# Input by columns, turned before it is scaled; 1/rms applied at eviction; VectorE's order of low halves and Ada units; two waits moved

**Profile.** The page is one execution under the profiler, slowest core; times in us unless marked ns, Lnnn a source line. Parts: engine busy times, 40 slices in busy tenths (PEclk is TensorE's granted clock), DMA queues, the critical chain, the costliest instruction groups (busy, mean ns, idle before and its releaser), DMA issues.

```text
span 2226.1 us, 29755 instructions
## 1 busy us (share of the span) xinstructions
PE 2122.8 (95%) x9732; PEld 1750.2 (79%) x9732; DVE 1574.5 (71%) x2514; ACT 1087.5 (49%) x1682; POOL 11.6 (1%) x25
## 2 busy tenths in 40 slices
PE   6999999998999999979899999999999979999988
PEld 5888788887887878758687778888888868778866
DVE  5666777776879797867776677877766565556654
ACT  5444455444444444436543444544444365867732
POOL 0000000000000000000000000000000000000000
PEclk9999999999999999989899999999999989999999
DMA  6776678776766656646677777777764536433333
GB/s 275 290 280 240 234 272 322 289 280 252 277 253 237 230 226 253 228 178 231 233 279 279 282 280 291 286 284 288 272 224 177 189 132 227 173 131 149 135 132 132
DMA packets 92593, 524.38 MB, mean 236 GB/s; under 512 B 10304, under 2 KB 10432, under 8 KB 46304
## 3 DMA queue, kind: packets, MB, share of 16 engines
q1 hardware_dynamic: 89936, 510.64, 62.0%
q0 software_dynamic: 2032, 8.46, 1.1%
q10 hardware_dynamic: 544, 4.19, 0.5%
HBM read 519.06 MB, written 4.19 MB: 235 GB/s over the span
## 4 chain that ended last, share of the span: by engine, by line
PE 27%; DMA 11%; DVE 6%; issue 3%; ACT 3%; SPq 1%; DVEq 0%; ACTq 0%
PE bank L422 24%; DMA ada_raw<-ada_units 10%; DVE w_lo L1397 3%; PE bank L440 1%; ACT w_hi L823 1%; DVE ada_raw L1408 1%; DMA raw<-units 1%; SPq L320 1%; PE bank L760 0%; PE bank L758 0%; PE bank L456 0%; PE bank L658 0%; PE bank L462 0%; ACT rbuf L1164 0%; DVE xa_lo L1854 0%
## 5 line engine op out<-in xcount | busy, mean ns | idle before, releaser
L823 ACT ACTIVATE w_hi<-raw 128x1024 fp32r<-128x1024 f32 (+1 forms) x704 | 720.7, 1045 | 939.6 <-PE bank L422 514.9
L1397 DVE TENSOR_TENSOR w_lo<-raw,w_hi 128x1024 fp32r<-128x1024 f32 (+1 forms) x704 | 829.2, 1206 | 230.7 <-ACT w_hi L823 229.9
L422 PE MATMUL bank<-w_hi,xa_hi 128*128 128x512 f32 x1952 | 775.9, 397 | 17.3 <-DVE w_lo L1397 8.5
L422 PE MATMUL bank<-w_hi,xa_lo 128*128 128x512 f32 x1952 | 764.7, 392 | 0.0
L422 PE MATMUL bank<-w_lo,xa_hi 128*128 128x512 f32 x1952 | 764.5, 392 | 0.0
L422 PEld LDWEIGHTS bank<-w_hi,xa_hi 128*128 128x128 f32 x1952 | 369.9, 189 | 101.0 <-issue 13.3
L422 PEld LDWEIGHTS bank<-w_hi,xa_lo 128*128 128x128 f32 x1952 | 369.3, 189 | 78.5
L422 PEld LDWEIGHTS bank<-w_lo,xa_hi 128*128 128x128 f32 x1952 | 369.9, 190 | 74.6
L422 PE MATMUL bank<-w_hi,xb_hi 128*128 128x512 f32 (+2 forms) x864 | 336.5, 389 | 8.1 <-DVE rbuf L1534 3.6
L422 PE MATMUL bank<-w_hi,xb_lo 128*128 128x512 f32 (+2 forms) x864 | 329.7, 382 | 0.0
L422 PE MATMUL bank<-w_lo,xb_hi 128*128 128x512 f32 (+2 forms) x864 | 329.4, 381 | 0.0
(11 more groups left out here) (233 smaller groups left out, 1238.3 us busy)
## 6 DMA issues: line engine op xcount, KB each, us to landing
raw<-units SPq DMA_DIRECT2D x352, 1024.0 KB, 4.8
ada_raw<-ada_units SPq DMA_DIRECT2D x258, 512.0 KB, 5.6
rows<-ln_rows POOLq DMA_DIRECT2D x8, 512.0 KB, 4.7
res<-x SPq DMA_DIRECT2D x2, 1024.0 KB, 6.2
held<-res ACTq DMA_DIRECT2D x1, 2048.0 KB, 8.5
rows<-norm_row POOLq DMA_DIRECT2D x2, 1024.0 KB, 6.8
res<-held ACTq DMA_DIRECT2D x1, 2048.0 KB, 7.9
out<-res SPq DMA_DIRECT2D x4, 512.0 KB, 7.6
```

The lines of the kernel that those rows point to most:

```text
L422: last = pe.matmul(ps[t][:, 0:cols], l, r, start=c == 0 and k == 0, stop=c == CPU * units_of - 1 and k == 2)
L823: act.activation(half_of(w_hi, n0, i), half_of(raw, n0, i), ACT.Copy).then_inc(hi_done, 1)
L1397: dve.tensor_tensor(half_of(w_lo, n0, i), half_of(raw, n0, i), half_of(w_hi, n0, i), ALU.subtract)\
```

**Old kernel.**

- median of 3 runs: 2223.49 us (2221.62 to 2225.32)
- the profiled execution's own time: 2228.05 us
- its span: 2226.1 us
- TensorE matmul busy: 2122.8 us (95%)
- VectorE busy: 1574.5 us (71%)
- ScalarE busy: 1087.5 us (49%)
- DMA, mean over the span: 236 GB/s

**Task.**

```python
def first_block(x, norm_a, w_in_a, w_grp_a, scale_a, w_out_a, norm_kv, w_k, w_v, norm_b, w_in_b, ...):
    # layer of the first kind
    hdn = rmsnorm(x, norm_a[i])
    proj = hdn @ w_in_a[i]
    u, gate = proj[..., :E_A], proj[..., E_A:]
    pooled = multiscale_causal_pool(u)
    y = jnp.einsum('bsgc,gcd->bsgd', pooled, w_grp_a[i]).reshape(b, s, E_A) * scale_a[i]
    x = x + (y * jax.nn.silu(gate)) @ w_out_a[i]
    kv_in = rmsnorm(x, norm_kv)          # k and v of the shared attention
    ...
    # layer of the second kind
    hdn = rmsnorm(x, norm_b[i])
    proj = hdn @ w_in_b[i]
    ...

def ada_mod(c, w, b):                    # second block: shift, scale and gate of each layer
    return (jax.nn.silu(c) @ w + b)[:, None, :]
```

**Patch.** The input comes in four pieces of 512 columns instead of two row tiles, between halves of the first weight unit; the table of constants comes in two parts. The first turns read the raw input `res`, not the scaled rows. The squares and the root are made after the eight turns, and the evictions of `in_a` multiply by 1/rms. In VectorE's streams the low halves of a weight unit now stand before the Ada unit and the Ada units are taken two units later; two Ada units of zeros fall away. The turns of the last gated block move behind the first unit of `out_a`, and `in_b` no longer waits for two turn banks and for all four quarters of its rows before its first unit, but for one quarter before each unit.

```diff
@@ sync
-            sp.dma_start(tab[:], tables).then_inc(tab_in, 16)
-            for t in range(NT):
-                sp.dma_start(res[:, t, :], x[t * P:(t + 1) * P, :]).then_inc(x_in[t], 16)
+            def load_x(i):
+                sp.dma_start(res[:, :, i * NB:(i + 1) * NB], x.rearrange("(t p) n -> p t n", p=P)[:, :, i * NB:(i + 1) * NB])\
+                    .then_inc(x_in[i], 16)
+            sp.dma_start(tab[:, 0:P], tables[:, 0:P]).then_inc(tab_in, 16)
             sp.dma_start(vec[:], vectors).then_inc(vec_in, 16)
...
-            for n in range(2):
+            load_x(0)
+            sp.dma_start(raw[0][:, 0:HALF], units[0][:, 0:HALF]).then_inc(first_in, 16)
+            load_x(1)
+            sp.dma_start(raw[0][:, HALF:], units[0][:, HALF:]).then_inc(raw_in[0], 16)
+            load_x(2)
+            load_unit(1)
+            load_x(3)
+            sp.dma_start(tab[:, P:], tables[:, P:]).then_inc(tab_in, 16)
+            for n in range(2, 4):
                 load_unit(n)
-            sp.dma_start(pool_tab, pools).then_inc(pool_in, 16)
             for m in range(2):
                 load_ada(m)
-            with Loop(sp, UNIT0["grp"] // 2) as j:
+            sp.dma_start(pool_tab, pools).then_inc(pool_in, 16)
+            for n in range(4, 6):
+                load_unit(n)
+            for m in range(2, 4):
+                load_ada(m)
+            with Loop(sp, UNIT0["grp"] // 2 - 1) as j:
                 for i in range(2):
-                    load_unit(2 + i, 2, j)
-                    load_ada(2 + i, 2, j)
-            n0, m0 = UNIT0["grp"] + 2, UNIT0["grp"] + 2
+                    load_unit(6 + i, 2, j)
+                    load_ada(4 + i, 2, j)
+            n0, m0 = UNIT0["grp"] + 4, UNIT0["grp"] + 2
@@ tensor
                 for g in {0: (2,), 1: (3,), 2: (4, 5), 3: (6, 7)}.get(i, ()):
+                    if src is res:
+                        pe.wait_ge(x_in[g // 2], 16)
                     turn(g0 + g, tiles(src, 2 * P * g))
...
-            pe.wait_ge(rows_begun, 1)
+            pe.wait_ge(x_in[0], 16)
             for g in range(2):
-                turn(TURN0["xa"] + g, tiles(side, 2 * P * g))
-            pe.wait_ge(xn_ready, 1)
+                turn(TURN0["xa"] + g, tiles(res, 2 * P * g))
...
-            b0 = BLOCK0["grp"] + 3
-            pe.wait_ge(bank_free[b0 % 2], read_out(b0))
-            for i in range(2):
-                turn(TURN0["ya"] + 6 + i, tiles(ubuf, 2 * P * i))
+            def turn_last_gated(q):
+                if q == 0:
+                    b0 = BLOCK0["grp"] + 3
+                    pe.wait_ge(bank_free[b0 % 2], read_out(b0))
+                    for i in range(2):
+                        turn(TURN0["ya"] + 6 + i, tiles(ubuf, 2 * P * i))
...
-            for g in (TURN0["q"] - 2, TURN0["q"] - 1):
-                pe.wait_ge(turn_free[g % 2], g // 2 + 2)
...
-            pe.wait_ge(xa_ready, 4)
+            def await_rows(q):
+                pe.wait_ge(xa_ready, q + 1)
             for b in range(4):
-                product("in_b", b, xa, then=lambda q: set_step(4 * b + q, 0, False))
+                product("in_b", b, xa, then=lambda q: set_step(4 * b + q, 0, False), before=None if b else await_rows)
@@ scalar
-            for t in range(NT):
-                act.wait_ge(x_in[t], 16)
-                steps.did(act.activation(side[:, t, :], res[:, t, :], ACT.Square, accum_out=stat[:, t:t + 1]))
-            steps.wait()
-            act.activation(stat[:, 2:4], stat[:, 0:2], ACT.Sqrt, scale=1.0 / D, bias=eps).then_inc(rms_ready, 1)
-            split_hi(0)
...
+            act.wait_ge(vec_in, 16)
+            for g in range(8):
                 hi_of(TURN0["xa"] + g, lambda cc: chunk(xa, 2 * g + cc), lambda cc: v("norm_a", 2 * g + cc))
+                if g < 2:
+                    first_hi(g)
+                elif g in (3, 5, 7):
+                    split_hi(UNIT0["in_a"] + g // 2)
+            act.wait_ge(c_in, 16)
+            act.activation(silu_row[:], silu_row[:], ACT.Silu).then_inc(c_ready, 1)
+            split_hi(UNIT0["in_a"] + 4)
+            for t in range(NT):
+                steps.did(act.activation(side[:, t, :], res[:, t, :], ACT.Square, accum_out=stat[:, t:t + 1]))
+            split_hi(UNIT0["in_a"] + 5)
...
-                    act.activation(ubuf[:, t, :], ps[t][:], ACT.Copy).then_inc(bank_free[par], 1)
+                    act.activation(ubuf[:, t, :], ps[t][:], ACT.Copy, scale=stat[:, 4 + t:5 + t]).then_inc(bank_free[par], 1)
@@ vector
                 for q in range(skip, units_of):
+                    split_lo(n0 + 2 + q, us, j)
                     if ada is not None:
-                        add_ada(ada + 2 + q, ms, j)
-                    split_lo(n0 + 2 + q, us, j)
+                        add_ada(ada + q, ms, j)
...
-            residual_rows(1)
-            split_lo(0)
...
+            for g in range(8):
                 lo_of(TURN0["xa"] + g, xa, 2 * g, HI0["xa"] + g + 1, lambda cc: v("norm_a", 2 * g + cc))
+                if g < 2:
+                    first_lo(g)
+                elif g in (3, 5, 7):
+                    split_lo(UNIT0["in_a"] + g // 2)
+            dve.wait_ge(c_ready, 1)
+            add_ada(0)
+            split_lo(UNIT0["in_a"] + 4)
+            add_ada(1)
+            split_lo(UNIT0["in_a"] + 5)
+            dve.wait_ge(rms_ready, 1)
+            dve.reciprocal(stat[:, 4:6], stat[:, 2:4]).then_inc(inv_ready, 1)
+            for m in range(2, 4):
+                add_ada(m)
```

More of the change, by code:

```diff
@@ L129 @@
 ADA_BLOCKS = (3 * D + 2 * D + 3 * D) // NB
-ADA_UNITS = ADA_BLOCKS * 8 + 2
+ADA_UNITS = ADA_BLOCKS * 8
 ADA0 = {"in_a": 0, "out_a": 4, "kv": 6, "in_b": 10, "out_b": 18, "in_v": 20, "in_uz": 24}
@@ L267, in build @@
         turn_bank, small_bank = banks[4:6], banks[6:8]
-        x_in = [sem(f"x_in{t}") for t in range(NT)]
+        x_in, first_in = [sem(f"x_in{i}") for i in range(4)], sem("first_in")
         tab_in, vec_in, mask_in, pool_in = (sem(n) for n in ("tab_in", "vec_in", "mask_in", "pool_in"))
@@ L363, in _ @@
         def _(pool):
-            pool.wait_ge(rows_begun, 1)
+            pool.wait_ge(lo_done, 4)
             pool.dma_start(silu_row[:], c_row.to_broadcast([P, D])).then_inc(c_in, 16)
@@ L387, in turn_ahead @@
                 for g in {0: (2,), 1: (3,), 2: (4, 5), 3: (6, 7)}.get(i, ()):
+                    if src is res:
+                        pe.wait_ge(x_in[g // 2], 16)
                     turn(g0 + g, tiles(src, 2 * P * g))
             def product(name, b, X, units_of=4, cols=NB, bs=0, us=0, j=0, first_group=None, chunk0=0, ahead=None,
-                        qs=None, n0=None, then=None, b0=None, split=None):
+                        qs=None, n0=None, then=None, b0=None, split=None, before=None):
                 b0 = BLOCK0[name] + b if b0 is None else b0
@@ L402, in product @@
                     slot = n % 2
+                    if before is not None:
+                        before(q)
                     for cc in range(CPU):
@@ L474, in _ @@
             pe.wait_ge(tab_in, 16)
-            pe.wait_ge(rows_begun, 1)
+            pe.wait_ge(x_in[0], 16)
             for g in range(2):
-                turn(TURN0["xa"] + g, tiles(side, 2 * P * g))
-            pe.wait_ge(xn_ready, 1)
+                turn(TURN0["xa"] + g, tiles(res, 2 * P * g))
             def in_a(j, first):
                 product("in_a", 0, xa, bs=2, us=8, j=j, first_group=TURN0["xa"] if first else None,
-                        ahead=(TURN0["xa"], side) if first else None)
+                        ahead=(TURN0["xa"], res) if first else None)
                 product("in_a", 1, xa, bs=2, us=8, j=j)
@@ L487, in in_a @@
                     pe.wait_ge(pool_in, 16)
+                    pe.wait_ge(tab_in, 32)
                 pe.wait_ge(bank_free[BLOCK0["in_a"] % 2], 4 + 2 * j)
@@ L528, in _ @@
                 product("out_a", b, xa, first_group=None if b else TURN0["ya"],
-                        then=lambda q: turn_residual(2 * b - 2 + q) if b and q < 2 else None)
+                        then=turn_last_gated if b == 0 else lambda q: turn_residual(2 * b - 2 + q) if q < 2 else None)
             def kv(j, first):
@@ L681, in _ @@
                             turn(g0 + 8 + 2 * b + i, tiles(vmix, D + (2 * b + i) * 2 * P))
-            pe.wait_ge(rows_begun, 2)
+            pe.wait_ge(rows_begun, 1)
             for g in range(2):
                 turn(TURN0["xq"] + g, tiles(side, 2 * P * g))
-            pe.wait_ge(xn_ready, 2)
+            pe.wait_ge(xn_ready, 1)
             for b in range(2):
@@ L697, in latents @@
                 if q == 0:
-                    pe.wait_ge(xn_ready, 3)
+                    pe.wait_ge(xn_ready, 2)
                     for i in range(2):
@@ L701, in latents @@
                 elif q == 2:
+                    pe.wait_ge(xn_ready, 3)
+                    turn(TURN0["kr"], [(t * P, small[:, 384 + t * RD:384 + (t + 1) * RD]) for t in range(NT)])
```

(102 more changed lines are left out.)

**Predicted.** The prediction took TensorE to bound almost the whole kernel, losing time where it stands still or runs at the low clock. Its terms, 11 + 5 + 8 + 2.5 = 26.5 us, took 2223.5 to 2197 us, range 2188 to 2207.

**Effect.** The edit saved 1.4% of the run time.

| | before | after |
|---|---|---|
| median | 2223.80 us (2221.62 to 2225.32, 4 runs) | 2191.22 us (2188.51 to 2193.60, 4 runs) |
| ratio after to before | | 0.9862, 95% interval 0.9844 to 0.9881 |
| span of the profiled execution | 2226.1 us | 2188.0 us |
| TensorE matmul busy | 2122.8 us | 2110.7 us |

The change makes the kernel 32.6 us faster by the medians and 30.7 us (1.4%) by the ratio, whose interval runs from 26 to 35 us. The two profiled spans differ by 38.1 us: the profiled execution of before was a late one (2228.05 us, above all its timed runs), that of after an early one (2189.68 us).

What follows compares the result with a forecast made beforehand.

Steps and rivals of the forecast that it cites:

- The start: Start of the kernel: raw input in pieces of columns and 1/rms at the eviction were to win 11 us.
- an earlier first product: At the start: first turn at 5 to 6 us, first product at 9 to 10 us, giving some 8 us.
- later stalls: Up to 40 us: row by row stalls of turns on a ScalarE and VectorE chain, another 3 us.
- The first border: End of the grouped product: 3.61 us turn wait plus some 1.5 us from the 0.79 clock; 5 us.
- The second border: Before the product for the queries: 5.85 us wait plus 2.5 us from the 0.69 clock; 8 us.
- Low halves ahead of the Ada work: VectorE's order: attacks the 11.4 us of waits for w_lo, part of them after Ada work; 2 to 3 us.
- The strongest way to the other side: Start bound by small transfers, later Ada units stalling the weights' queue: 2228 us; chance of slower by over 0.2%: 0.02.

**Why the prediction was right, and where its sum was off.**

The forecast was 2197 us (2188 to 2207) and the kernel took 2191.2. The main cause of the gain, as the runs show it, is three parts, none of them small. Each was measured by putting that part alone back into the changed kernel: with the two waits at the stage borders put back it took 15.9 us more (2207.2 us), with VectorE's old order 13.4 us more (2204.6 us), with the old start 9.8 us more (2201.1 us). Each of these distances is known to within some 6 us. The forecast had the borders right and the start nearly so, and took VectorE's order for a small term.

That the total stayed within the range is in part luck. With the order's term at its measured 13.4 us in place of 2.5, the forecast's own sum would be 37.4 us and its time 2186 us, below the range. The whole change brought 32.6 us, less than the three parts put back singly (39.1 us).

**The start, forecast at 11 us: near in size, not in its course.** The forecast took some 8 us from an earlier first product and 3 us from later stalls. The first product matmul was forecast at 9 to 10 us and came at 12.68 us, 5.7 us earlier than before. Three things stand between the first turn (forecast at 5 to 6 us, at 6.33 us in the trace) and it that the forecast does not name: the load of ScalarE's activation table (1.28 us at 7.50 us), low halves of the first weight unit (1.23 us), and a further group of turns in front of the product (0.7 us). In the kernel before, that load stood at 0.88 us, off the path: the change itself put it on the path. With the table loaded early the product came at 11.38 us, of which 0.24 us are input that landed earlier.

When the first stage ended, TensorE was 7.6 us ahead of the kernel before; of the 1.9 us beyond the first product, no run shows the cause, but the stretch of 20 to 40 us had a clock of 1.00, where it had been 0.91. Putting the start back cost 9.8 us. With the start alone left of the change, though, the gain was 4.9 us by the medians and 1.5 us by the ratio.

The Trainium skill ("ScalarE: Activation LUTs", What ACT_TABLE_LOAD costs) gives, for every switch to a different set of functions, some 1283 ns for the load and 1380 ns for a drain with it. The load agrees with the 1.28 us here; the drain does not show, since moving the load away brought the first product 1.30 us forward and not 2.66.

**The first border, forecast at 5 us: right.** TensorE had waited 3.61 us for a turn that only the fourth unit of the next product needs (a turn is a transposition that TensorE makes of a piece of activations), and its granted clock was 0.79 in that stretch. With the turn behind the first unit TensorE's lead over the kernel before grew by 5.6 us there, and with the turn put back it grew by 0.2.

**The second border, forecast at 8 us: right.** 5.85 us of standing still and a clock of 0.69 in the stretch behind it; the lead grew by 8.8 us. In both cases the lower clock was about a third of the worth, and the row that shows it is not the wait but the stretch behind the wait. Both borders together cost 15.9 us when put back. None of it had moved to a later wait: from 225 to 530 us TensorE of the changed kernel waited 0.2 us in all, because the first unit of the next product had all its inputs at both borders.

**Low halves ahead of the Ada work, forecast at 2 to 3 us: this is the term that was mis-sized; it measured 13.4 us.** The step that failed was to size it from one line, the 11.4 us that matmuls waited for `w_lo` (the low halves of the weights, which VectorE makes), less what was thought to lie outside the Ada work. That line undercounts, because matmul rows of 0.39 us follow each other every 0.23 us and hide short gaps: the weight loads waited 17.1 us for the same thing. With the old order put back they waited 20.4 us, with the new one 5.6, and the difference of 14.8 us is close to the 13.4 us measured. That agreement is of one pair of traces: with the borders put back as well, the weight loads waited 10.9 us with the old order and 6.2 with the new, and the times differed by 9.9 us (14.2 by the ratios). The cause stood in another row, which the forecast did not use: VectorE's 206.8 us of waiting for Ada transfers, 133 times. An Ada unit (512 KB for the vector products of the modulation) is loaded behind the weight unit whose low halves it preceded on VectorE, so the low halves of a weight unit that was there waited for a transfer that was not. It is the wait for the landing that cost, not the 1.2 us of Ada work: with the Ada units ahead both on VectorE and in the queue (2197.2 us), that wait fell to 4.4 us, and from 512 us on TensorE gained as much on the kernel before as with the low halves ahead (23.4 and 22.4 us to 1717 us, against 18.1 us with VectorE's order alone put back). That kernel lost its 5.9 us nearly all in one wait of 5.24 us at 55.63 us, where the queue held a weight unit back behind an Ada load.

**The strongest way to the other side** was a start bound by small transfers and a queue stalled by the later Ada units, at 2228 us. It did not come. The first piece of the input was there at 6.33 us, and the transfers of 20 to 40 us ran at 328 GB/s, where they had been at 149.

**What stays open.** No run puts back the taking of the Ada units two units later or the two units of zeros by themselves. Put back one by one, the three parts cost 39.1 us together, and the whole change brings 32.6. With intervals of about 4 us on each kernel's ratio this excess is not established. But with the start alone left the kernel took 2217.1 us and was by its ratio 1.5 us faster than before (interval from 2 us slower to 5 us faster), where the start put back cost 9.8 us. So the excess, if it is real, lies with the start more than between the other two: by the ratios, VectorE's order was worth 13.3 us with the new borders and 14.2 us with the old ones, and the borders 14.9 us with the new order and 15.8 us with the old one (by the medians 13.4 and 9.9, 15.9 and 12.5). It fits a gain at the start that VectorE's old order partly loses again in chance waits for transfers; the runs of the kernel with the start alone lay 17 us apart, those of the changed one 5 us. No run here isolated it.

**What to carry to other kernels.**

On an in-order engine that serves the critical path, put the operation that the path needs ahead of the one whose operand is still in transit, or load in the order of use; the in-order engine's own waits for transfers show where such a swap lies, but not what it is worth (206.8 us of them here for 13.4 us of time). TensorE's weight loads came nearer to it than its matmuls (17.1 and 11.4 us of waits in the kernel before). The two border waits here were worth their idle time and half as much again, with a lower clock behind each (3.61 and 5.85 us of idle time, 5.6 and 8.8 us of lead), because the first unit after them had its inputs. A change of what an engine does first can move a load of its tables onto the path: look for it in the first microseconds of the trace. A difference that stands between two single traces at one place may be the chance of one of them: look whether the other kernels of the study have it there too.

**What the hardware showed that was not expected.**

ScalarE loaded its activation table directly ahead of its first operation in every kernel here, but not always behind the wait for that operation's data. In the kernel before, the load stood at 0.88 us and the operation waited until 3.80 us for the constants. In the kernel after, the load came only at 7.50 us, when the first turns were done, and so on the path. With one copy of a single column ahead of everything it stood at 0.88 us again.

The runs of the kernel with only the start changed lay 17.1 us apart (10 runs). Those of every other kernel with more than one run lay 3.2 to 8.3 us apart, the kernel before in its 13 runs 8.2 us. What spreads them is not shown.
